# A trunk layer with a mixture of experts: the fifth expert loaded by column pieces, the last tile's rows on ScalarE and GpSimd, row selection spread out, a gate row moved, homes released by halves

### What is the reference?

```python
x = x + g1 * mix                     # mix ends in "@ w_out", 1024 x 1024
h = rmsnorm(x, norm2_g) * (1 + sc2) + sh2
# hierarchical MoE: best group of 4, best 2 of its 8 experts, SwiGLU with d_expert = 256
g_sel  = argmax(h @ w_gr + b_gr);  top_v, top_i = top_k(e_in, 2)
a = einsum('td,edf->tef', t, w1);  u = einsum('td,edf->tef', t, w3)
y = einsum('tef,efd->td', silu(a) * u * combine, w2)
x = x + g2 * y
```

### What was edited?

Expert 4's first part is loaded in five strided pieces: once a tile's output product is done, its 128 columns of each merged row are filled (`load_under_tile`). The last tile's `h2` is scaled by ScalarE and shifted by GpSimd in place of `modulated(4)` on VectorE. The selection products of the first unit are spread over the wait for the last tile, with `table(4)` ahead of tiles 3 and 4. `second_gate_row(0)` stands behind the first hidden product, `pair_T(1)` between the two gate rows. Experts 6 and 7 are loaded in halves, the first half when the first half of unit 0's hidden product has read its home.

```diff
 W13_PIECES = [4 if 2 <= i < NBUF else 1 for i in range(len(STREAM))]
+MERGED = 4
+W13_PIECES[MERGED] = TT
+W13_PIECES[NBUF] = W13_PIECES[NBUF + 1] = 2
 W2_PIECES = [2 if 2 <= i < NBUF or i % NBUF == NBUF - 1 else 1 for i in range(len(STREAM))]
...
+            def load_under_tile(i, t):
+
+                lo, full = TILE[t] * P, W13 // NT
+                last = full + (1 if full * NT + lo < W13 else 0)
+                home, w = wexp[i][0], a["w_e"][STREAM[i][1], :, 0:W13]
+                cut = lambda v: v[:, lo:(last - 1) * NT + lo + P]
+                part = lambda v: bass.AP(v.tensor, v.offset, [list(v.ap[0]), [NT, last], [1, P]])
+                sp.dma_start(part(cut(home)), part(cut(w))).then_inc(w13_loaded[i], 16)
+
...
                     load_w13(5, (t - 1,))
+                    sp.wait_ge(s_wo, 2 * t)
+                    load_under_tile(MERGED, t - 1)
                 if t == LT:
...
             sp.dma_start(out["y"][tokens_of(TT - 1), :], x1[:, TT - 1, :]).then_inc(s_x1d, 16)
+            load_under_tile(MERGED, TT - 1)
             load_w2(3)
-            load_w13(4)
             sp.wait_ge(s_x1d, 16 * TT)
...
                     n_x = sp.value_load(xinfo[0:1, XCH:XCH + 1], min_val=1, max_val=XCH)
+                if u == 0:
+                    sp.wait_ge(s_wo, 2 * TT + 1)
+                    for i in AFTER[0]:
+                        load_w13(i, (0,))
                 if AFTER[u]:
...
                 for i in AFTER[u]:
-                    if i in AT[LAST]:
+                    if u == 0:
+                        load_w13(i, (1,))
+                    elif i in AT[LAST]:
                         load_piece(i, wexp[i % NBUF][0][:, 0:W13 // 2], 0, W13 // 2, w13_loaded[i % NBUF])
...
-            def first_rows(t):
+            def first_rows(t, ks=range(KD)):
...
                 pe.wait_ge(s_h2, t + 1)
-                for k in range(KD):
+                for k in ks:
                     ins = mm(psum[:, 0, k * P:(k + 1) * P], h2[t][:, k * P:(k + 1) * P], first_hot[t],
...
             x1_T(4, 1)
+            first_rows(0, range(0, KD // 2))
             logits(4, 1)
+            first_rows(0, range(KD // 2, KD))
             table(3)
             counts_ahead(4)
-            pe.wait_ge(s_x1, 2 * TT)
-            for t in range(3):
-                first_rows(t)
+            first_rows(1)
             prefix(4)
+            first_rows(2)
+            table(4).then_inc(s_tabf, 1)
             first_rows(3)
-            table(4).then_inc(s_tabf, 1)
             first_rows(4).then_inc(s_xT, 1)
...
                 halves = [(lo, wexp[i % NBUF][0], xgT[u % 2][:, :, lo:lo + C]) for lo, i in zip((0, C), AT[u])]
-                hidden(H_SLOT[u % 2], halves, range(0, KD // 2))
+                ins = hidden(H_SLOT[u % 2], halves, range(0, KD // 2))
+                if u == 0:
+                    ins.then_inc(s_wo, 1)
                 if u:
...
             pe.wait_ge(s_lgd, TT)
-            second_gate_row(0)
             pe.wait_ge(s_cntd, 2)
             hidden_of(0)
+            second_gate_row(0)
+            pair_T(1)
             pe.wait_ge(s_g2r, 1)
             second_gate_row(1)
-            pair_T(1)
             pe.wait_ge(s_xsel, 1)
...
             take_x1T(4, 1)
+            act.wait_ge(s_r2, TT)
+            act.wait_ge(s_x1, 2 * TT + 1)
+            A(h2[LT], h2[LT], ACT.Copy, scale=tiny("ss2", 2 * LT, 1)).then_inc(s_r2, 1)
             act.wait_ge(s_h2, TT)
...
                 A(g2_row[:, i, :], psum[:, 2, :], ACT.Copy).then_inc(s_g2r, 1)
-            take_pair_T(1)
+                if i == 0:
+                    take_pair_T(1)
             act.wait_ge(s_g2r, 2)
...
                 dve.wait_ge(s_x1, 2 * t + h + 1)
-                step(v.tensor_tensor(h2[t][:, n], x1[:, t, n], a2_row[:, n], ALU.mult))
+                last = v.tensor_tensor(h2[t][:, n], x1[:, t, n], a2_row[:, n], ALU.mult)
+                if (t, h) == (LT, 1):
+                    last.then_inc(s_x1, 1)
+                else:
+                    step(last)
...
             residual(4, 1)
+            variance(4)
             weights(3)
-            variance(4)
             places(3)
-            modulated(4)
+            dve.wait_ge(s_r2, TT)
             select(4)
...
                 rstd(tiny("ss2", 2 * t, 1), 1, s_r2, add_eps=False)
+            pool.wait_ge(s_r2, TT + 1)
+            g.tensor_tensor(h2[LT], h2[LT], b2_row, ALU.add).then_inc(s_h2, 1)
```

More of the change, by code:

```diff
@@ L459, in build @@
         s_mdone = sem("merged_ready")
-        s_wo = sem("wout_filled")
-        s_x1 = sem("x1_ready")
+        s_wo = sem("wout_filled_then_first_hidden_half")
+        s_x1 = sem("x1_ready_then_last_tile_gained")
         s_sq2 = sem("x1_squares")
         s_var = sem("variance_ready")
-        s_r2 = sem("rstd2_ready")
+        s_r2 = sem("rstd2_ready_then_last_tile_scaled")
         s_h2 = sem("h2_ready")
```

### What did one profiled run look like?

The page is one execution under the profiler, slowest core; times in us unless marked ns, Lnnn a source line. Parts: engine busy times, 40 slices in busy tenths (PEclk is TensorE's granted clock), DMA queues, the critical chain, the costliest instruction groups (busy, mean ns, idle before and its releaser), DMA issues.

```text
span 1046.3 us, 11771 instructions
## 1 busy us (share of the span) xinstructions
PE 987.6 (94%) x4340; PEld 588.9 (56%) x4340; DVE 515.8 (49%) x1018; ACT 232.9 (22%) x464; POOL 264.7 (25%) x268
## 2 busy tenths in 40 slices
PE   8999999999899999999999999999999998878785
PEld 7666566655555677777777777745574333322231
DVE  3478651246645345567667555537673322222223
ACT  3223430134545311111111111111111222111121
POOL 0333210112630223445365334200010211211201
PEclk9999999999999999999999999999999999998998
DMA  9844355000000371221312411274379999999995
GB/s 369 338 155 180 131 216 207 1 6 2 1 1 1 101 292 51 84 68 51 101 51 70 163 60 61 80 280 163 113 293 366 337 403 399 398 427 399 403 407 175
DMA packets 37770, 193.67 MB, mean 185 GB/s; under 512 B 7674, under 2 KB 12602, under 8 KB 27856
## 3 DMA queue, kind: packets, MB, share of 16 engines
q1 hardware_dynamic: 32944, 182.31, 45.3%
q0 software_dynamic: 4624, 10.06, 3.9%
q10 hardware_dynamic: 144, 0.52, 0.1%
HBM read 185.50 MB, written 14.09 MB: 191 GB/s over the span
## 4 chain that ended last, share of the span: by engine, by line
PE 80%; DMA 11%; DVE 3%; issue 2%; ACT 1%; SPq 1%; POOL 0%; POOLq 0%; DVEq 0%; ACTq 0%
PE psum L1113 23%; PE psum L1331 7%; PE psum L869 7%; PE psum L1147 7%; PE psum L1189 7%; DMA r_bv<-in_w_e 4%; PE psum L1347 4%; PE psum L963 3%; DMA r_w<-in_w_ada 3%; PE psum L1047 3%; DMA r_w<-in_w_e 2%; PE psum L1063 2%; PE psum L1074 2%; PE psum L992 2%; DMA r_w<-h_scratch,tab 2%
## 5 line engine op out<-in xcount | busy, mean ns | idle before, releaser
L1113 PE MATMUL psum<-r_h,r_w 128*128 128x320 f32 x512 | 143.6, 433 | 0.0
L2607 POOL TENSOR_TENSOR r_w<-r_w 128x512 f32<-128x512 f32 x64 | 84.6, 1330 | 221.8 <-PE psum L1113 155.6
L1113 PEld LDWEIGHTS psum<-r_h,r_w 128*128 128x128 f32 x512 | 97.1, 190 | 40.6 <-issue 0.3
L1113 PE MATMUL psum<-r_ys,r_w 128*128 128x320 f32 x384 | 111.2, 432 | 0.0
L1113 PEld LDWEIGHTS psum<-r_ys,r_w 128*128 128x128 f32 x384 | 73.0, 190 | 30.4
L1616 ACT ACTIVATE r_bv<-r_bv 128x320 f32<-128x320 f32 x64 | 30.1, 470 | 239.1 <-DVE r_bv L2144 239.1
L2635 POOL DMA_INDIRECT out_y<-r_bv,tab x17 | 26.8, 1576 | 201.8 <-DVE r_bv L2408 201.8
L1189 PE MATMUL psum<-r_w,r_bv 128*128 128x512 f32 x160 | 72.2, 597 | 0.0
L2153 DVE TENSOR_TENSOR r_t<-psum,r_t 128x320 f32<-128x320 f32 x112 | 52.3, 484 | 9.3 <-PE psum L1147 7.9
L2144 DVE TENSOR_TENSOR sqbuf<-psum,r_bv 128x320 f32<-128x320 f32 x32 | 15.7, 492 | 64.3 <-PE psum L1113 64.3
L2130 DVE SCALAR_TENSOR_TENSOR r_t<-r_bv,r_t 128x320 f32<-128x320 f32 x48 | 46.7, 974 | 1.2 <-ACT r_bv L1616 1.2
(11 more groups left out here) (461 smaller groups left out, 2009.3 us busy)
## 6 DMA issues: line engine op xcount, KB each, us to landing
r_a<-in_w_ada SPq DMA_DIRECT2D x8, 2048.0 KB, 8.7
r_w<-in_w_gate SPq DMA_DIRECT2D x32, 512.0 KB, 4.7
r_a<-in_w_e SPq DMA_DIRECT2D x6, 2048.0 KB, 31.4
r_c<-in_w_e SPq DMA_DIRECT2D x5, 2048.0 KB, 30.5
r_c<-in_w_e SPq DMA_DIRECT2D x8, 1024.0 KB, 34.8
r_w<-in_w_e SPq DMA_DIRECT2D x4, 2048.0 KB, 34.5
r_ys<-in_w_e SPq DMA_DIRECT2D x4, 2048.0 KB, 36.0
r_bv<-in_w_e SPq DMA_DIRECT2D x4, 2048.0 KB, 37.0
```

What stands on the lines that cost most here:

```text
L1113: ins = mm(gate_bank(u, n), w[:, k, :], x[:, k, :], start=(k == 0), stop=(k == HK - 1))
L2607: g.tensor_tensor(w_mix[n], x, y, op).then_inc(s_wm, 1)
```

### How long did it take before?

| | |
|---|---|
| median of 3 runs | 1050.33 us (1050.26 to 1055.65) |
| profiled execution, its own time | 1048.16 us |
| its span, mean granted TensorE clock | 1046.3 us, 0.984 |
| busy: PE, PEld, DVE, ACT, POOL | 94%, 56%, 49%, 22%, 25% |
| moved by DMA | 193.67 MB, mean 185 GB/s |

### What was expected?

From about 805 us the DMA engines were taken as the bound, the end following unit 1's hidden product. Unit 0 1.5 us sooner and 3 us more behind it gave 1050.3 + 1.4, rounded down to 1051 us, range 1046 to 1055.5.

### What happened to the run time?

Run time went up by 0.70%.

The changed kernel took 1059.87 us (median of 9 runs, 1057.6 to 1061.95), the kernel before 1050.49 beside it (9 runs). The ratio is 1.0070, with a 95% interval of 1.0057 to 1.0084. The medians themselves lie 9.4 us apart, a quotient of 1.0089, just outside that interval; the ratio and its interval are used from here on, and 0.0070 of 1050 us are 7.4 us.

The account below looks back on a forecast made before the run.

Parts of the forecast that it names:

- What sets the end: DMA queue around 802-804 us: it runs empty, restarts with expert 8; the end moves with unit 1's hidden product.
- The early loads: Ahead of expert 8's load: 2 MB moved forward, 5 us at 418 GB/s, only makes the queue run dry sooner.
- The gate rows: Between unit 0's and unit 1's hidden products: one more gate row, 1.98 us, and an exposed copy, 1.03: 3 us more.
- the sum: Up to unit 1: unit 0 some 1.5 us sooner, 3 us more behind it, unit 1 and the end 1.4 later.
- possible gain: TensorE keeps full clock in the selection, gathers land sooner, unit 1 comes 5 us earlier: 1045 us; chance of faster 0.14.
- The selection: Before unit 0's hidden product: table(4) nearly 2 us sooner, both selections' end only about 0.5; unit 0 some 1.5 sooner.

### Why was the prediction wrong?

The prediction was 1051 us, no change, in a range of 1046 to 1055.5; the kernel took 1059.87.

**What sets the end: right.** The prediction held that the end follows the moment at which unit 1's hidden product frees its homes for expert 8, since the DMA queue is empty then and full from there on. In the changed kernel and in six with parts of it undone or altered, the delay of expert 8 after the last output product agrees with the measured ratio: 7.1 us later and a ratio of 1.0070 for the change, 0.26 us and 1.0007 with the last tile back on VectorE and the gate rows in their old place.

**The early loads: right.** They were said to bring nothing, since the queue runs dry ahead of expert 8 whether 2 MB more or less lie in front. With the loads alone put back as before, the kernel was as slow as the changed one (ratio 1.0070 for both, the former to within 0.0025), and only the pause of the DMA engines was shorter, some 6 us for 9.

**The gate rows: right in kind, too small in size.** About 3 us more were forecast between unit 0's and unit 1's hidden products, for one gate row and one exposed copy; 3.3 us came (8.90 for 5.57). What the sum lacked is TensorE's clock. Behind the waits that the new order opens, the granted clock fell to about 0.5, the level of 1.2 GHz, and the first half of unit 1's product took 5.06 us instead of 3.58. With products of constants filling the wait of 1.2 us for the second copy, it took 3.58 at a clock of 1.00. The prediction named the clock only as a possible gain.

**The selection: the step that failed.** Unit 0's hidden product was to start 1.5 us sooner, since the last tile's table product (`table(4)`), which now stands ahead of two selections of rows, was to come nearly 2 us sooner: an estimate for which no row was given. The hidden product started 2.2 us later, and the table product ended 15.95 us after the last output product, where it had ended after 14.75. The sum had no term for what the last tile's new place does to VectorE, as if its scaling and addition left that engine and cost it nothing. But GpSimd's addition of 2.35 us and the memset of 1.80 behind it held two of VectorE's operations of four columns, 3.62 and 1.84 us as recorded, and 3.6 us together from the first one's start to the second one's end, where they took some 0.35 before. TensorE then waited 4.42 us, and went on at a clock of 0.53. With the memset moved ahead, the first was held 1.94 us, until the addition's end, and the second took 0.22. With the last tile on VectorE again both were short, TensorE waited 2.31 us, the table product ended after 13.2 us and unit 0 started 2.8 us sooner than in the changed kernel. The Trainium skill says so in "SBUF — State Buffer", under "Who interferes with whom": VectorE's second port pair is GpSimd's only one, `tensor_scalar` can take both pairs, and of two that want the pair "the other **fully blocks** (not throttle)". The trace agrees, 3.62 us for 0.23. The same section of the Trainium skill has operations with two inputs in SBUF collide only with a GpSimd operation that reads; that agrees as well, since before, such an operation of 1,024 columns ran in 1.28 us beside the memset, and in 1.28 or 1.29 us for the four tiles ahead, where GpSimd had no work beside it.

A smaller slip is in the sum itself. With the last tile on VectorE again, the table product did come 1.5 us sooner than before the change, and yet unit 0 started only 0.6 us sooner and not 1.5. One selection of 1.85 us already stood behind the table product, so one more came to stand there: that leaves 0.15 of 2 us, where the sum has 0.5. (And 3.0 less 1.5 is 1.5, where it has 1.4.)

**The main cause** of the loss is the way from the last tile to unit 1's hidden product, 7.1 us longer after the last output product: 2.2 up to unit 0's start, 3.3 in the gate rows, 1.5 by the clock in unit 1's first half, and 0.1 in unit 0's product itself. Against the forecast, which had unit 0 start 1.5 us sooner, 3.7 us are missing at that place alone: the forecast had most of what the gate rows cost, and nothing of what the last tile did. Of the loss itself the larger share is the gate rows' new place: with them alone put back the ratio fell from 1.0070 to 1.0035, and from 1.0061 to 1.0007 where the last tile was back on VectorE too; expert 8 came 2.7 and 5.7 us sooner. The last tile's part, undone alone, gave 1.0061, since a lower clock further on took most of it back; with the gate rows in their old place it was worth the step from 1.0035 to 1.0007, and 4.1 us of expert 8's delay. The two overlap through TensorE's clock, so they can't be added.

**Open:** why the clock fell behind some waits and not behind others. With the last tile and the gate rows both in their old places TensorE waited 2.31 us in the selection and kept a clock of 1.00; with the memset moved ahead it waited 2.85 us and went on at 0.50; and in the kernel before, it stood at 0.50 from 770 to 772 us, behind waits of 0.69 and 0.55 us. Open too is some 2 us of the difference of the medians, 9.4 us, of which the way up to expert 8 has 7.1.

### What carries over to other kernels?

Where a DMA queue runs empty ahead of a release, bytes moved in front of it can buy nothing, as here: find the instruction that makes the release, and count every reordering by what it does to that one. Before work goes to GpSimd, list VectorE's `tensor_scalar` in the same microseconds, small ones too: here one of four columns was held for 3.62 us. A product put behind another to start that one sooner is still ahead of the next, and with it come the copy that used to hide and the clock that the wait may cost (here 5.06 us for 3.58).

### What did the runs show that had not been expected?

A held VectorE operation is recorded as busy, not as idle: 3.62 us for four columns, so that it is not listed as a wait of VectorE. It stands out by its length against the same line elsewhere (0.23 us). Not all of VectorE was held: beside the same addition of GpSimd a `tensor_reduce` of four columns took 0.16 us, as before.

GpSimd's next operation can start while VectorE is still held. In the changed kernel the first `tensor_scalar` lasted through addition and memset; in the kernel that adds products of constants on TensorE further on, and whose code is the same here, it got through at the addition's end (1.87 us) and the second was held by the memset (1.85 us). In both kernels the hold ended with the memset.
